# Seven block products in place of eight in the down projection of 12 of 16 tiles, the mixer's projections moved one phase, transposes on TensorE

**Profile.** How to read it: one execution, slowest core, us unless ns; L and a number is a source line. 1 busy time by engine, 2 the same in 40 slices (tenths; PEclk the granted TensorE clock), 3 DMA queues, 4 the chain that set the end, 5 groups by cost and what they waited for, 6 DMA issues and landing times.

```text
span 2442.7 us, 33504 instructions; the slowest of 8 cores (2438.1 to 2442.7 us)
## 1 busy us (share of the span) xinstructions
PE 2407.3 (99%) x11447; PEld 1103.6 (45%) x11447; DVE 1263.5 (52%) x2008; ACT 557.4 (23%) x791; POOL 180.2 (7%) x333
## 2 busy tenths in 40 slices
PE   7999999999999999999999999999999999999998
PEld 3444444444444444444444444444444444444443
DVE  4753646545374553645536465354654536545344
ACT  3212313212132221312213122131321213212010
POOL 3111010000000000001000000000100000000000
PEclk9999999999999999999999999999999999999999
DMA  9899996566545555554556545665456655554563
GB/s 185 144 174 196 234 234 192 143 168 176 150 156 153 158 173 155 155 160 153 163 154 176 148 144 162 164 179 144 156 146 168 173 149 162 151 160 155 153 187 108
DMA packets 161525, 400.92 MB, mean 164 GB/s; under 512 B 66992, under 2 KB 67120, under 8 KB 159184
## 3 DMA queue, kind: packets, MB, share of 16 engines
q1 hardware_dynamic: 93600, 331.92, 43.5%
q0 software_dynamic: 12704, 52.70, 14.1%
q10 hardware_dynamic: 55056, 14.16, 3.6%
HBM read 384.21 MB, written 50.86 MB: 178 GB/s over the span
## 4 chain that ended last, share of the span: by engine, by line
PE 94%; DMA 3%; DVE 1%; issue 1%; POOL 0%; ACT 0%; DVEq 0%; POOLq 0%; SPq 0%; ACTq 0%
PE ps L696 24%; PE ps L699 24%; PE ps L805 23%; PE ps L629 8%; PE ps L516 4%; PE ps L595 4%; PE ps L472 4%; DMA sb_ring<-w_down 1%; DMA sb_ring<-wpT 1%; PE ps L570 1%; DMA scr_dn<-sb_ring 0%; PE ps L441 0%; DVE sb_lnst L231 0%; PE ps L852 0%; PE ps L886 0%
## 5 line engine op out<-in xcount | busy, mean ns | idle before, releaser
L696 PE MATMUL ps<-sb_hT,sb_ring 128*128 128x512 bf16 x2816 | 666.9, 380 | 1.6 <-ACT sb_hT L673 1.3
L699 PE MATMUL ps<-sb_hT,sb_ring 128*128 128x512 bf16 x2816 | 665.4, 379 | 0.0
L805 PE MATMUL ps<-sb_ring,sb_aT 128*128 128x512 bf16 x2704 | 588.0, 379 | 2.3 <-DMA sb_ring<-w_down 2.3
L710 DVE TENSOR_TENSOR sb_aT<-sb_silr,ps 128x512 bf16<-128x512 f32 x352 | 241.7, 687 | 454.8 <-ACT sb_silr L708 452.4
L696 PEld LDWEIGHTS ps<-sb_hT,sb_ring 128*128 128x128 bf16 x2816 | 275.5, 98 | 334.2 <-issue 4.0
L699 PEld LDWEIGHTS ps<-sb_hT,sb_ring 128*128 128x128 bf16 x2816 | 275.7, 98 | 332.6 <-issue 0.8
L805 PEld LDWEIGHTS ps<-sb_ring,sb_aT 128*128 128x128 bf16 x2704 | 263.9, 98 | 320.4 <-issue 3.9
L708 ACT ACTIVATE sb_silr<-ps 128x512 f32<-128x512 f32 x352 | 209.0, 594 | 727.8 <-PE ps L699 532.3
L818 DVE SCALAR_TENSOR_TENSOR sb_hr<-sb_hr,ps 128x512 f32<-128x512 f32 x120 | 74.4, 682 | 481.3 <-PE ps L805 481.3
L241 POOL TENSOR_TENSOR sb_lnst<-sb_lnst,sb_mhalf 128x1 f32<-128x1 f32 x191 | 111.5, 584 | 1653.9 <-DVE sb_lnst L238 1653.9
L629 PE MATMUL ps<-sb_wout,sb_mixT 128*128 128x512 bf16 x960 | 217.0, 379 | 0.0
(11 more groups left out here) (102 smaller groups left out, 1126.3 us busy)
## 6 DMA issues: line engine op xcount, KB each, us to landing
sb_ring<-scr_gu SPq DMA_DIRECT2D x315, 512.0 KB, 3.9
sb_ring<-scr_dn SPq DMA_DIRECT2D x144, 512.0 KB, 3.7
out<-sb_hr SPq DMA_DIRECT2D x62, 512.0 KB, 5.5
sb_hr<-x SPq DMA_DIRECT2D x61, 512.0 KB, 6.6
sb_ring<-w_gate_up POOLq DMA_DIRECT2D x37, 512.0 KB, 15.1
sb_xT<-xT POOLq DMA_DIRECT2D x14, 1024.0 KB, 11.7
scr_gu<-sb_ring SPq DMA_DIRECT2D x22, 512.0 KB, 12.7
sb_ring<-w_down POOLq DMA_DIRECT2D x16, 512.0 KB, 17.0
```

Source lines behind the costliest of these rows:

```text
L696: ins = t.matmul(ps[:, bg, :], lhsT=ring[:, s, 256 * k:256 * k + 128], rhs=hT[:, k, :], start=(k == 0), stop=(k == 7))
L699: ins = t.matmul(ps[:, bu, :], lhsT=ring[:, s, 256 * k + 128:256 * k + 256], rhs=hT[:, k, :], start=(k == 0), stop=(k == 7))
L710: S.task("dve", lambda v: v.tensor_tensor(out=aT[:, j, :], in0=silr[:, q, :], in1=ps[:, bu, :], op=ALU.mult), reads=[f"sil{q}"], excl=[bn( ...
L805: ins = t.matmul(ps[:, bd[b], :], lhsT=aT[:, k, b * 128:(b + 1) * 128], rhs=ring[:, s, 512 * kk:512 * kk + 512], start=(k == 0), stop=(k = ...
```

**Old kernel.**

| what | value |
|---|---|
| time, median | 2442.86 us |
| profiled execution: its own time | 2444.3 us |
| profiled execution: span of the slowest core | 2442.7 us |
| PE busy | 2407.3 us (99%) |
| DVE busy | 1263.5 us (52%) |
| ACT busy | 557.4 us (23%) |
| DMA queue of SyncE (q1) | 331.92 MB, 43.5% of 16 engines' span |
| HBM read, written | 384.21 MB, 50.86 MB |
| granted TensorE clock, all cores | 0.996 to 0.997 |

**Computes.**

```python
proj = einsum('bsd,dc->bsc', x, w_in)                    # x (32, 2048, 1024)
xp, zg = proj[..., :512], gelu(proj[..., 512:])          # zg = u | v
pool_out = (window means of 2/4/8/16 of xp, minus xp) @ pool_w * pool_scale
sgu_out = u * (tril(w_s) @ layer_norm(v) + b_s)          # chunks of 128 positions, 4 heads
h = layer_norm(alpha * x + concat(pool_out, sgu_out) @ w_out)
gate, up = split(h @ w_gate_up)                          # 2 x 2816 columns
out = layer_norm(alpha * h + (silu(gate) * up) @ w_down) # 2816 -> 1024
```

**Change tried.** In tiles 3 to 14 the down projection is computed as a 2x2 block product with seven products (Winograd's form of Strassen's method). The four token blocks are split by parity into two halves, the hidden blocks into two times 11, the output columns into two times 512. A product is three slots of 22 matmuls in all. VectorE forms the sums S1 to S4 of the activations; the four sums of the weights are formed once, in tile 2, and kept in HBM (`scr_t`), so a down phase has 21 slots that read 77 blocks of 128 KB, where it had 12 slots and 44 blocks. Running sums are copied from PSUM bank to PSUM bank by ScalarE (`fork`). The v and p projections move from the gate and up slots of the tile before to the down slots of the tile before that one; u, the gating and the output projection move to earlier slots. The transposes are TensorE's in all tiles.

```diff
-DN_GROUPS = (4, 4, 4, 4, 4, 2)
+DN_GROUPS = (4, 4, 3, 4, 4, 3)
+DN_K0 = (0, 4, 8, 11, 15, 19)
+KH = NJ // 2
+W_TILES = range(3, NMT - 1)
+W_ORDER = ([(1, g) for g in range(3)] + [(5, g) for g in range(3)] + [(2, 0), (2, 1)] + [(6, g) for g in range(3)] +
+           [(2, 2)] + [(7, g) for g in range(3)] + [(3, g) for g in range(3)] + [(4, g) for g in range(3)])
+T_PLACE = {5: 0, 4: 1, 7: 2, 6: 3}
...
+    scr_t = nc.dram_tensor("scr_t", [4, 3, 128, 4, 512], BF16, kind="Internal").ap()
...
-        gvr = sb("gvr", [128, 2, 512], F32)
+        gt = sb("gt", [128, 4, 512], F32)
+        gvr, t1r = gt[:, 0:2, :], gt[:, 2:4, :]
...
+        def bank_seed():
+            b = next(b for b in free_banks if whole[b])
+            free_banks.remove(b)
+            return b
...
+        def slots_of(mt):
+            return [("g", j, 0) for j in range(NJ)] + ([("w", *c) for c in W_ORDER] if mt in W_TILES
+                                                       else [("d", *c) for c in chunks])
+        slots = [slots_of(mt) for mt in range(NMT)]
+        START = [sum(len(x) for x in slots[:mt]) for mt in range(NMT + 1)]
+        queue = [(mt, i) for mt in range(NMT) for i in range(len(slots[mt]))]
...
+            if kind == "w" and a > 3:
+                nk, t = DN_GROUPS[g], T_PLACE[a]
+                return (ring[:, s, 0:512 * nk], None, scr_t[t, g, :, 0:nk, :].rearrange("p k c -> p (k c)"),
+                        [f"scrt{k}" for k in range(DN_K0[g], DN_K0[g] + nk)])
+            half, kg = (a, g) if kind == "d" else ((0, g), (0, 3 + g), (1, 3 + g))[a - 1]
+            nk, k0 = DN_GROUPS[kg], DN_K0[kg]
+            return (ring[:, s, 0:512 * nk], wdn_d[half, :, k0:k0 + nk, :].rearrange("p k c -> p (k c)"),
+                    scr_dn[half, kg, :, 0:nk, :].rearrange("p k c -> p (k c)"), [f"scrd{half}{kg}"])
...
+        s1_v = tgt[:, 0:KH * 256].rearrange("p (k q t) -> p k q t", k=KH, q=2)
+        S1_N = ["gv0", "gv1", "t10"]
+        a_v = aT[:].rearrange("p k (q h t) -> p k q h t", q=2, h=2)
...
+        def t_load(k):
+            g, kk = place(k)
+            for h in range(2):
+                S.dma("sp", tg_v[k % 4][:, 2 * h:2 * h + 2, :], scr_dn[h, g::3, :, kk, :].rearrange("q p c -> p q c"),
+                      reads=[f"scrd{h}{g}", f"scrd{h}{g + 3}"], writes=TG_N[k % 4][h])
+
+        def t_make(k):
+            t = [tg_v[k % 4][:, f, :] for f in range(4)]
+            n0, n1 = TG_N[k % 4]
+            for o, x, y, wr in ((0, 2, 0, n0), (2, 3, 2, n1), (3, 3, 0, n1), (1, 1, 3, n0)):
+                S.task("dve", lambda e, o=o, x=x, y=y: e.tensor_tensor(out=t[o], in0=t[x], in1=t[y], op=ALU.subtract),
+                       reads=n0 + n1, writes=wr)
+
+        def t_store(k):
+            g, kk = place(k)
+            S.dma("sp", scr_t[:, g, :, kk, :].rearrange("f p c -> p f c"), tg_v[k % 4],
+                  reads=TG_N[k % 4][0] + TG_N[k % 4][1], writes=[f"scrt{k}"])
...
-            return (pe, post, 1) if mt < 3 else (None, by_dma, 0)
+            return pe, post, 1
...
-                    for b in range(4):
-                        fill[b - b % 2].append(it_v(m, b))
-                        fill[b - b % 2 + 1].insert(b % 2, it_vn(m, b))
-                    for i, g in enumerate((3, 2, 1, 0)):
-                        fill[4 + i].append(it_p(m, g))
                     for h in range(4):
-                        fill[8 + h - h % 2].append(it_s(m, h))
-                        fill[8 + h - h % 2].append(it_u(m, h))
-                o0 = 13 if mt else 9
+                        fill[h - h % 2] += [it_s(m, h), it_u(m, h)]
+                o0 = 10 if mt else 9
                 for b in range(4):
-                    fill[o0 - 4 + 2 * b].append((None, lambda gb=m * 4 + b: load_x(gb), 0))
+                    fill[o0 - (3 if mt else 4) + 2 * b].append((None, lambda gb=m * 4 + b: load_x(gb), 0))
                     fill[o0 + 2 * b].append(it_o(m, b))
                     fill[o0 + 1 + 2 * b].insert(0, it_on(m, b))
-                for b, s in enumerate((1, 2, 3, 8)):
+                for b, s in enumerate((11, 13, 15, 16) if mt in W_TILES else (1, 2, 3, 8)):
                     fill[NJ + s].append(it_t(m, b))
+            if mt + 2 < NMT:
+                n0 = NJ + (12 if mt in W_TILES else 3)
+                for b in range(4):
+                    fill[n0 + b].append(it_v(mt + 2, b))
+                    fill[n0 + b + 1].insert(0, it_vn(mt + 2, b))
+                for i, g in enumerate((3, 2, 1, 0)):
+                    fill[n0 + 4 + i].append(it_p(mt + 2, g))
+            if mt in W_TILES:
+                for s, k0, k1 in ((15, 0, 4), (19, 4, 8), (NJ, 8, KH)):
+                    fill[s].insert(0, (None, lambda k0=k0, k1=k1: s1_make(k0, k1), 0))
+                fill[NJ].insert(1, (None, s3_make, 0))
+            if mt == W_TILES[0] - 1:
+                for k in range(KH):
+                    a = 4 + 6 * (k // 4) + k % 4
+                    for ds, f in ((0, t_load), (2, t_make), (3, t_store)):
+                        fill[a + ds].append((None, lambda k=k, f=f: f(k), 0))
             return fill
+
+        def a_part(i, k0, k1):
+            lo = 0 if i in (1, 7) else KH
+            return a_v[:, lo + k0:lo + k1, :, 1 if i in (4, 7) else 0, :]
...
+        def s1_make(k0, k1):
+            S.task("dve", lambda v: v.tensor_tensor(out=s1_v[:, k0:k1], in0=a_part(7, k0, k1), in1=a_part(4, k0, k1),
+                                                    op=ALU.add),
+                   reads=a_names(7, k0, k1) + a_names(4, k0, k1), writes=S1_N)
+
+        def s3_make():
+            S.task("dve", lambda v: v.tensor_tensor(out=a_part(7, 0, KH), in0=a_part(1, 0, KH), in1=a_part(7, 0, KH),
+                                                    op=ALU.subtract),
+                   reads=a_names(1, 0, KH) + S1_N, writes=a_names(7, 0, KH))
+
+        def s2_make(q):
+            S.task("dve", lambda v: v.tensor_tensor(out=s1_v[:, :, q], in0=s1_v[:, :, q], in1=a_part(1, 0, KH)[:, :, q],
+                                                    op=ALU.subtract),
+                   reads=a_names(1, 0, KH) + S1_N, writes=S1_N)
+
+        def s4_make(q):
+            S.task("dve", lambda v: v.tensor_tensor(out=a_part(2, 0, KH)[:, :, q], in0=a_part(2, 0, KH)[:, :, q],
+                                                    in1=s1_v[:, :, q], op=ALU.subtract),
+                   reads=S1_N, writes=a_names(2, 0, KH))
+
+        def ffn_w(mt, fill, rs):
+            bk = {}
+            seen = {}
...
+            def fork(src, dst):
+                for q in range(2):
+                    S.task("act", lambda a, x=bk[src, q], y=bk[dst, q]: a.activation(
+                        out=ps[:, y, :], in_=ps[:, x, :], func=AF.Copy), excl=[bn(bk[src, q]), bn(bk[dst, q])])
...
+            REGION = {1: "x", 2: "x", 5: "e", 6: "y", 3: "y", 7: "z", 4: "w"}
+            SEEDS = {1: "y", 6: "z", 7: "w"}
+
+            def done(i):
+                if i in SEEDS:
+                    fork(REGION[i], SEEDS[i])
+                if i == 5:
+                    for q in range(2):
+                        s2_make(q)
+                    for q in range(2):
+                        evict(q, 0, 1, bk["e", q], ALPHA, False)
+                        evict(q, 1, 1, bk["e", q], ALPHA, False)
+                    free("e")
+                if i == 2:
+                    for q in range(2):
+                        s4_make(q)
+                    for q in range(2):
+                        evict(q, 0, 0, bk["x", q], ALPHA, False)
+                    free("x")
+                    for q in range(2):
+                        stat(q, 0, 0, False)
+                if i == 7:
+                    for q in range(2):
+                        evict(q, 1, 1, bk["z", q], 1.0, False)
+                    free("z")
+                    for q in range(2):
+                        stat(q, 1, 1, False)
+                if i == 3:
+                    for q in range(2):
+                        evict(q, 0, 1, bk["y", q], 1.0, False)
+                    free("y")
+                    for q in range(2):
+                        stat(q, 0, 1, True)
+                if i == 4:
+                    for q in range(2):
+                        evict(q, 1, 0, bk["w", q], ALPHA, False)
+                    free("w")
+                    for q in range(2):
+                        stat(q, 1, 0, True)
+
+            for c, (i, g) in enumerate(W_ORDER):
+                issue_to(START[mt] + NJ + c + RING - 1, casts=False)
+                s = slot_of[mt, NJ + c]
+                seen[i] = seen.get(i, 0) + 1
+                last = seen[i] == 3
+                nb = 0
+
+                def pe(i=i, g=g, s=s, last=last):
+                    r = REGION[i]
+                    new = (r, 0) not in bk
+                    if new:
+                        for q in range(2):
+                            bk[r, q] = bank_hold()
+                    for q in range(2):
```

(163 more changed lines are left out.)

3 lines of the change are left out of this document (1 added, 2 removed).

**Effect.** Run time went down by 0.85%.

The changed kernel takes 2421.6 us (median) against 2442.81 us: a ratio of 0.9915, 95% interval 0.99 to 0.9929. That is 21 us less. Medians here are over all runs, a few in a slower state of the chip among them; ratios and their intervals compare fast runs alone. The profiled execution took 2421.75 us and its slowest core 2420.2 us, at a mean granted clock of 0.995 to 0.997 on all cores.

The account below looks back on a forecast made before the run. TensorE was taken to bound the kernel: 57 us of matmuls removed and 23 us of transposes added net -34 us, 2409 us without waits; 10 us of new waits make 2419 us, range 2402 to 2450.

Parts of the forecast that it names:

- 57 us away for 264 matmuls: Down phases of twelve tiles: seven products need 154 matmuls instead of 176, at 0.216 us each, saving 57 us.
- 23 us for transposes: TensorE, the 13 tiles that used DMA: 52 groups of eight transposes at 0.45 us each add 23 us.
- 10 us for new waits: Estimated new waits: 0.5 us on each of twelve tiles and 4 us on tile 2, 10 us in all.
- VectorE between products 5 and 6: Down phase: both halves of S2 take 3.7 us against 16 matmuls' 3.5 us; TensorE may wait some tenths per tile.
- VectorE's lag where phases meet: Where phases meet, the fuller VectorE may lag a little; part of 0.5 us on each of twelve tiles.
- The weight sums in tile 2: Tile 2: 44 more VectorE operations and traffic for the weight sums, priced at 4 us.
- The rival, weight traffic: Down phase: if DMA can't exceed 175 GB/s, 8.5 us more per tile, 2510 us; slower by over 2%: chance 0.06.

**Why the prediction was right.**

**The main cause.** TensorE's queue was full and stayed full, so the kernel got shorter by the matmuls that the seven products leave out, less the transposes that TensorE took over. With the old eight products put back and all else of the change kept, the kernel took 2486.65 us, 65 us more than the changed kernel's 2421.6 us. With TensorE's transposes alone added to the kernel before, it took 2466.81 us, 23.8 us more. A tile with seven products takes 146.43 us from one down phase to the next, 2.96 us less than before: 22 matmuls at 0.216 us are 4.75 us, four groups of transposes at 0.45 us are 1.79 us. Where the two kernels differ in the products alone (tile 14, whose down phase has no v and p projections), putting the eight products back costs 4.75 us, 115.75 against 111.00. Of the 65 us, 57 are these matmuls; the rest is 1.11 us a tile around a wait of the moved v projection beside the old down projection and a later start, less two waits of the changed kernel that are gone.

**The sum.** The prediction took 57 us away for 264 matmuls, added 23 us for transposes and 10 us for new waits, and came to 2419 us. The first two terms measured as forecast. The waits measured about 11 us on the slowest core (33.6 us net forecast, 22.5 us of span gained): 7.8 us where phases meet and 3.3 us beside the old down projection. That this total met the 10 us forecast is luck: the waits that it priced tile by tile came to nothing, and others stood in their place:

- *VectorE between products 5 and 6.* Product 6 needs S2, a sum of activations that VectorE forms after product 5. Forecast: two halves of S2 in 3.7 us against 3.5 us of other matmuls, some tenths of wait in each tile. Measured: 1.89 us for both, no wait. The rate came from 512 columns that are read from PSUM as f32 (0.68 us); S2 is bf16 in SBUF, 1408 columns in 0.89 us. The Trainium skill's page "VectorE: DVE Perf Modes", section "Rules for kernel authors", gives tensor_tensor twice the rate on dense bf16 from SBUF to SBUF. The trace agrees: 0.63 ns a column against 1.33. On f32 in SBUF, 512 columns of tensor_tensor took 0.69 us as well, so it was the type, and not PSUM, that made the rate wrong.
- *VectorE's lag where phases meet.* Forecast: part of 0.5 us in each of twelve tiles. Measured: nothing in ten, and 3.9 us on the slowest core (2.2 to 4.0 us over all cores) at each of the two boundaries where p projections of a tile that begins a sequence come last. It was GpSimd's order that let VectorE's lag through: the clearing of 16 columns stood behind steps that waited for VectorE, held ScalarE's eviction of the p banks, and TensorE found no free bank for 2.0 us. On the slowest core it then ran at half clock for a while, which cost 1.7 us more than on cores whose clock stayed up. With the clearing put ahead, both waits went, those periods fell to 146.42 us on every core, and the kernel took 2417.82 us.
- *The weight sums in tile 2.* Forecast: 4 us. Measured: none. The period with the 44 VectorE operations (0.42 us each) is 152.28 us, and so is the next one without them, and with eight products and no weight sums the same two are 152.36 and 152.28.
- *The v projection beside the old down projection.* Not forecast. In tiles 0 to 2 the shifted v waits 0.95 us for a bank that VectorE still empties; these three tiles together are 5.4 us longer than before (3.3 us of it around these waits, 1.8 us transposes that DMA did before).

**The rival, weight traffic.** A seven-product down phase reads 77 blocks of weights instead of 44. Forecast: if a down phase could not move more than 175 GB/s, 2510 us. It moved 203 GB/s, and 270 GB/s in the phase without v and p projections, with no wait of TensorE. The 175 GB/s of before was what that phase asked for and no limit; a demand read as a ceiling would have put the time 90 us off. The margin is real all the same: with the transposes back on DMA, the phase at 270 GB/s broke down. On the slowest core TensorE waited 20.1 us for transposes and 4.2 us for loads there, and that kernel took 2442.75 us, 21 us more than the changed one, although nine of its twelve seven-product periods were 1.79 us shorter. So the transposes on TensorE, which cost 24 us by themselves in the kernel before, are what keeps the gain here.

**What to carry to other kernels.**

Where TensorE's stream has no gaps, count matmuls: what leaves it comes off the time one to one, until another resource first stops keeping up, so look at the phase with the densest loads first, not at the mean. Work that is free on DMA in one kernel may not be once the loads get denser; price it at the new density. When a stage moves, follow the small instructions of the helper engines as well: a memset of 0.11 us in an in-order queue held a PSUM bank, and with it TensorE.

**What the runs showed of the hardware.**

- 1.05 MB of DMA transposes (4224 of their packets) took 30.8% of the DMA engines' time in a crowded 63 us and landed 24.2 us after issue (median), against 5.6 to 9.9 us in steady phases of the same core. One issue held ScalarE's queue for up to 9.7 us instead of 1.2 to 4.3. The Trainium skill's page "Advanced Engine Details and Errata", section "X-Bar Transpose (TRN2)", calls transposing DMAs as fast as regular ones. Here they were not, in the DMA engines' time per byte: by a factor of 1.9 in a down phase of the kernel before (18.4% of 38 us for 1.05 MB, against 51.4% for 5.59 MB of plain loads) and of 4.9 in the crowded phase (30.8% against 65.6% for 10.92 MB).
- After a standstill of 2.0 us the granted clock on one core was 0.50 from 1136 to 1138 and 1.00 again from 1140 on, with matmuls running from 1135.14. The same standstill of 2.0 to 2.1 us, at two places on eight cores, was followed by 0.50 in six cases and by no drop in ten. At the 0.95 us wait in tile 0 the windows show 1.00 throughout.
- ScalarE copied running sums from PSUM bank to PSUM bank at 0.58 us for 512 columns, and TensorE went on accumulating onto them.
